# Split-operand buffers placed at multiples of 256 bytes, all others at multiples of 64

**Profiler page.** The page is one execution under the profiler, slowest core; times in us unless marked ns, Lnnn a source line. Parts: engine busy times, 40 slices in busy tenths (PEclk is TensorE's granted clock), DMA queues, the critical chain, the costliest instruction groups (busy, mean ns, idle before and its releaser), DMA issues.

```text
span 1503.4 us, 24649 instructions
## 1 busy us (share of the span) xinstructions
PE 1452.4 (97%) x9704; PEld 1264.1 (84%) x9704; DVE 1172.4 (78%) x1247; ACT 900.8 (60%) x843; POOL 74.4 (5%) x109
## 2 busy tenths in 40 slices
PE   6999999999999999989999999999999999999995
PEld 5999889999998999867888888888878888888874
DVE  2557877666577668868789889898898898988987
ACT  2647555333334765556677776776767767767764
POOL 3100000000000100014000000000000000000000
PEclk9999999999999999998999999999999999999998
DMA  9995387644544734465899999999999999999997
GB/s 336 362 328 161 100 306 265 212 142 139 169 145 165 231 127 151 157 230 176 321 362 360 349 374 343 365 361 343 373 342 356 372 344 365 360 345 359 346 363 273
DMA packets 220615, 423.82 MB, mean 282 GB/s; under 512 B 8159, under 2 KB 80009, under 8 KB 220502
## 3 DMA queue, kind: packets, MB, share of 16 engines
q1 hardware_dynamic: 215670, 405.46, 76.9%
q0 software_dynamic: 4832, 16.79, 3.4%
HBM read 414.09 MB, written 8.13 MB: 281 GB/s over the span
## 4 chain that ended last, share of the span: by engine, by line
PE 78%; DVE 7%; ACT 3%; issue 2%; DMA 1%; POOL 0%; DVEq 0%; ACTq 0%; POOLq 0%
PE bank L840 16%; PE bank L842 16%; PE bank L841 16%; PE bank L843 7%; PE bank L844 7%; PE bank L845 7%; PE bank L1436 1%; PE bank L1011 1%; DVE w_lo L1989 1%; PE bank L862 1%; ACT w_hi L1590 1%; DMA raw_ring<-in_e_down_dram 1%; DVE w_lo L1980 1%; PE bank L1491 1%; PE bank L1492 1%
## 5 line engine op out<-in xcount | busy, mean ns | idle before, releaser
L1989 DVE TENSOR_TENSOR w_lo<-raw_ring,w_hi 128x2048 fp32r<-128x2048 f32 x261 | 597.6, 2291 | 88.3 <-ACT w_hi L1682 87.4
L1682 ACT ACTIVATE w_hi<-raw_ring 128x2048 fp32r<-128x2048 f32 x262 | 502.8, 1919 | 229.7 <-PE bank L842 206.7
L840 PE MATMUL bank<-w_hi,xg_hi 128*128 128x512 f32 (+1 forms) x768 | 295.9, 385 | 4.9 <-DVE xg_lo L2539 3.4
L842 PE MATMUL bank<-w_hi,xg_lo 128*128 128x512 f32 (+1 forms) x768 | 290.7, 379 | 0.0
L841 PE MATMUL bank<-w_lo,xg_hi 128*128 128x512 f32 (+1 forms) x768 | 290.5, 378 | 0.0
L843 PE MATMUL bank<-act_hi,w_hi 128*128 128x320 f32 x704 | 221.7, 315 | 0.7 <-issue 0.5
L844 PE MATMUL bank<-act_lo,w_hi 128*128 128x320 f32 x704 | 217.6, 309 | 0.0
L845 PE MATMUL bank<-act_hi,w_lo 128*128 128x320 f32 x704 | 217.5, 309 | 0.0
L1980 DVE TENSOR_TENSOR w_lo<-raw_ring,w_hi 128x2048 fp32r<-128x2048 f32 x65 | 148.5, 2287 | 63.0 <-ACT w_hi L1590 62.9
L840 PEld LDWEIGHTS bank<-w_hi,xg_hi 128*128 128x128 f32 x768 | 145.5, 189 | 30.9 <-DVE xg_lo L2539 3.6
L842 PEld LDWEIGHTS bank<-w_hi,xg_lo 128*128 128x128 f32 x768 | 145.4, 189 | 29.5
(11 more groups left out here) (403 smaller groups left out, 1885.5 us busy)
## 6 DMA issues: line engine op xcount, KB each, us to landing
raw_ring<-in_e_up_dram SPq DMA_DIRECT2D x89, 1024.0 KB, 5.5
raw_ring<-in_e_gate_dram SPq DMA_DIRECT2D x88, 1024.0 KB, 5.6
raw_ring<-in_e_down_dram SPq DMA_DIRECT2D x88, 1024.0 KB, 5.5
raw_ring<-in_w_ada_dram SPq DMA_DIRECT2D x24, 1024.0 KB, 9.4
raw_ring<-in_w_in_dram SPq DMA_DIRECT2D x24, 1024.0 KB, 7.9
raw_ring<-in_w_ff_gate_dram SPq DMA_DIRECT2D x11, 1024.0 KB, 5.5
raw_ring<-in_w_ff_up_dram SPq DMA_DIRECT2D x11, 1024.0 KB, 5.4
raw_ring<-in_w_ff_down_dram SPq DMA_DIRECT2D x11, 1024.0 KB, 4.8
```

The source lines that it names most:

```text
L840: pe.matmul(out, xh, wh, start=start, stop=False)
L842: return pe.matmul(out, xl, wh, start=False, stop=stop)
L1682: act.activation(w_hi[:, (NSPLIT + i) % SPL, :], moe_raw(i % NR), ACT.Copy).then_inc(hi_ready.sem, 1)
L1989: dve.tensor_tensor(w_lo[:, r, :], moe_raw(i % NR), w_hi[:, r, :].bitcast(F32), ALU.subtract).then_inc(lo_ready.sem, 1)
```

**Old kernel.**

- median of 3 runs: 1505.6 us (1505.44 to 1507.34)
- profiled execution, own time: 1505.16 us
- its span in the trace: 1503.4 us
- mean granted TensorE clock: 0.987 of 2.4 GHz
- HBM read / written: 414.09 MB / 8.13 MB
- `w_lo` of an expert chunk (VectorE, 261 of them): 2291 ns each
- `w_hi` of an expert chunk (ScalarE, 262 of them): 1919 ns each
- matmuls with 320 moving columns of `act`, `y`, `tok`: 3 x 704, 3 x 96, 3 x 80; 308 to 315 ns each

**Reference program.**

```python
D_MODEL, SEQ, DEPTH, DEC_BATCH, DEC_SEQ, D_FF, N_EXPERTS, TOP_K = 1024, 256, 2, 8, 8, 2816, 8, 2

def swiglu(h, wg, wu, wd):
    return einsum('btf,fd->btd', silu(einsum('btd,df->btf', h, wg)) * einsum('btd,df->btf', h, wu), wd)

for l in range(DEPTH):
    h = x * (1.0 + sc1) + sh1
    y = token_mixer(h, ...)              # h @ w_in, gMLP and HGRN2, mix @ w_out
    x = layer_norm(ALPHA * x + gt1 * y, ln1_w[l], ln1_b[l])
    h = x * (1.0 + sc2) + sh2
    f_out = swiglu(h, ...) if l % 2 == 0 else moe_swiglu(h, ...)   # 8 experts, 2 per token
    x = layer_norm(ALPHA * x + gt2 * f_out, ln2_w[l], ln2_b[l])
```

**Patch.** The helper through which all buffers in the on-chip memory are made gets one more argument: buffers of type float32r (the split operands) start at multiples of 256 bytes, all others at multiples of 64. Sizes, order and all instructions stay; only start addresses move.

```diff
--- before.py
+++ after.py
@@ -176,7 +176,7 @@
 
     with ExitStack() as ctx:
         def sb(name, shape, dt=F32, c=ctx):
-            return c.enter_context(nc.sbuf_tensor(name, shape, dt))
+            return c.enter_context(nc.sbuf_tensor(name, shape, dt, align_bytes=256 if dt == F32R else 64))
 
         def signal(name, per=1, base=0):
             return Signal(ctx.enter_context(nc.semaphore(name)), per, base)
```

**Outcome.** Run time went down by 0.92%.

The changed kernel takes 1492.3 us (1491.5 to 1492.8, 4 runs) against 1505.8 us (1505.4 to 1507.3, 4 runs): a ratio of 0.9908, 95% interval 0.9890 to 0.9925. It is faster by 13.6 us, where no change was forecast.

What follows compares the result with a forecast made beforehand. The prediction took TensorE to bound the kernel almost everywhere, with DMA queues nearly full in the expert stage. Its sum was 1505.6 - 0 = about 1505.5 us, range 1501.5 to 1508.5 us.

Steps and rivals of the forecast that it cites:

- The sum: Whole kernel: 1505.6 - 0 = about 1505.5 us, no gain from moving buffers.
- TensorE bounds the kernel, and no instruction changes: Almost everywhere: TensorE busy 97% of the span, 78% of the chain; the change only moves buffers.
- The splits on VectorE and ScalarE: DVE's and ACT's splits: claimed to be off the path.
- one rate at two placements speaks against the address: Matmuls of 320 and 512 columns: both 0.459 ns a column at different residues, so address not the cause.
- The comparison itself: `y_hi` moving at 224 (320 columns, 1.47 us per ten) against `w_hi` moving at 128 (512 columns, 2.35 us).
- The strongest way to slower: 2640 matmuls of 320 columns: operand reads at one residue collide, 3 ns each, +8 us, 1514 us; slower by over 0.2% 0.08.
- the case for faster: Dense stage: 2640 matmuls times 13 ns, 35 us, about 1470 us; experts little, DMA share 0.98; one chance in ten.

**Why the prediction was wrong.**

**The cause of the measured outcome.** It is the distance between the start addresses of the two operands that TensorE reads in the expert matmuls with 512 moving weight columns, taken modulo 256 bytes. There it streams the weights while, in the records, it already loads the next stationary operand. The kernel before had the weights at 128 and the stationary operands at 224 modulo 256; the changed kernel has both at 0. Whenever the two have the same residue modulo 256, whichever it is (0, 128 and 224 were tried), one such matmul follows the last after 228 ns instead of 234 ns. With nothing moved but the stationary operands of the experts, to the residue of the weights, such a matmul followed after 227.6 ns and the kernel ran at 0.9913 (0.9892 to 0.9934) of the time before, against 0.9908 (0.9890 to 0.9925) for the whole change. That alignment to 256, or to 64, has no part in it is shown by two kernels with all split operands at 128 and at 224 modulo 256: they ran at 0.9899 (0.9883 to 0.9916) and 0.9925 (0.9901 to 0.9948). Why a shared residue helps was not measured, and that the two reads disturb each other is a guess from their overlap.

**The sum, as it should have been.** 2,976 matmuls times 6.0 ns (234.1 less 228.1) are 17.9 us. Of these, 1.8 us come back as longer waits between such matmuls: all their distances together fell by 16.1 us only. The other matmuls of the stage take 2.4 us more: 0.75 us with 256 weight columns (121.7 ns where it was 119.7), 1.13 us in the transposes and 0.56 us in the scatter matmuls, waits between them included. To rounding that leaves the 13.6 us by which the stage became shorter.

**What held: TensorE bounds the kernel, and no instruction changes.** The chain that ended last still lies to 77% on TensorE, and the instruction counts are the same. The splits on VectorE and ScalarE, which the prediction put off the path, take the same time at both placements: 2291 and 2292 ns, 1919 and 1920 ns. VectorE has 7% of the chain before and 6% after, so they are nearly off it, not wholly.

**The step that failed: one rate at two placements speaks against the address.** The prediction compared matmuls of 320 columns, whose moving operand starts at 224 modulo 256, with matmuls of 512 columns, whose moving operand starts at 128. Both took 0.459 ns a column, 10% over the 0.417 ns of the granted 2.4 GHz, and it concluded that the address has no part. The reading of the rate was right, and it even holds at a third width. The conclusion was not. In the kernel before, the time beyond the columns at 2.4 GHz grows with the columns; in the changed kernel it is about the same for each matmul (mean start to start inside a run of matmuls of one kind):

| moving columns | at 2.4 GHz, ns | before, ns | over | after, ns | over |
|---|---|---|---|---|---|
| 256 (`xg` stationary) | 106.7 | 117.7 | 11.0 | 119.6 | 12.9 |
| 320 (`act` moves) | 133.3 | 146.7 | 13.4 | 146.7 | 13.4 |
| 512 (`aT` stationary) | 213.3 | 234.3 | 21.0 | 227.1 | 13.8 |

So an equal share lost at two widths did not say what the same matmul does at another placement. At 320 columns both placements give 146.7 ns. With 512 columns the kernel before lost about 7 ns more than the changed one, and with 256 columns 2 ns less.

**The comparison itself was of the wrong things.** It set the start of one moving operand against that of another, with other stationary operands, shapes and stages. What counts is the moving against the stationary operand, and in both kinds of matmul that it compared these lie 96 bytes apart, with the signs reversed. Two kinds of matmul in the kernel before do have one residue for both operands. The scatter matmuls (`GT` moves, `y_hi` and `y_lo` are stationary, all at 224) move 320 columns and stand mostly 146 or 147 ns apart. The gather matmuls (`G` moves, `tok_hi` and `tok_lo` are stationary, all at 224) move 256 columns and where they follow closely stand mostly 120 ns apart. None with 512 columns does, and only these gained, so no row of before could have shown the gain.

**The strongest way to slower had the sign wrong.** The prediction feared that two operands at one residue would collide and cost 3 ns a matmul. With 320 columns, where it priced the collision, nothing moved (147 ns in both), and with 512 columns one residue is the fast case. A grain of it is there: with 256 weight columns the distance went from 119.7 to 121.7 ns, and with the weights alone moved it was 118.8 ns.

**The stage was wrong in the case for faster.** It put the gain, if there was one, at 35 us in the dense stage and gave the experts little because the DMA share was 0.98 there. The first 690 us did not move (687.2 and 687.6 us to the first expert matmul), and all 13.6 us came from the experts. The DMA followed: 350 to 356 GB/s in the steady part, at a share of 0.98 and 0.99. A share of 0.98 was no ceiling for a gain of this size; the waits of ScalarE's split for TensorE (203.0 us before, 173.2 us after) said that there was slack, while those for the gate weights' DMA rose from 9.3 to 19.1 us.

**The two reads, and the other engines.** The Trainium skill ("SBUF — State Buffer", section "Who interferes with whom") gives TensorE two read ports, one for the moving operand and one for the weight load, and calls them independent; it adds that "PE and ACT never wait on anyone". By that rule the distance of the two operands would change nothing. The measurement decides otherwise here: moving only the stationary operand took the 512-column matmuls from 234.1 to 227.6 ns. It agrees with the rule in so far as the other engines seem to have no part: in the few distances in which the trace has neither VectorE nor ScalarE at work the mean was 233.7 ns before (14 of them) and 227.0 ns after (13).

**What stays open.** Differences of 0, 96, 128 and 224 bytes modulo 256 were tried, no others. That 256 is the modulus is supported by two things: a difference of 128 gave only part of the gain (232.5 ns), and in the changed kernel `xg0` and `xg1` lie at differences of 256 and 0 modulo 512 from the weights and both show the short distance (mean 228.9 ns from 800 to 870 us, with `xg0`, and 228.8 ns from 1300 to 1400 us, with `xg1`). Distances between these were not tried. The runs also do not tell whether it is the stationary operand of the same matmul that counts or that of the next one, which is loaded meanwhile: in the experts nearly always both have the same residue.

**What to carry to other kernels.**

Where TensorE bounds a kernel with long streams of load-and-multiply pairs, look at the start addresses of the stationary and the moving operand of the same matmul modulo 256 bytes, and try making them equal with a pad; here it was worth 6 ns of 234 with 512 moving columns, nothing with 320, and a loss of 2 ns with 256. A loss of the same share at several widths (10.3%, 10.0% and 9.8% here) does not rule the layout out. Only traces in which the same matmul stands at two layouts do.

**What the runs showed of the hardware that was not expected.**

- The distance between two 512-column matmuls is not noise around a mean but a repeating pattern. In the down projections of the kernel before, twelve in a row stood at 238, 229, 231, 231, 238, 237, 231, 234, 235, 234, 231, 238 ns, and the next chunk gave the same twelve numbers.
- With one residue for both operands the stream settles. After the scatter matmuls the first ones of a chunk stand at 235, 232, 231 ns, and then nearly all at 226 to 228 ns (medians of 49 such places). These start-up distances are the same to within 1 ns with all split operands at 0, at 128 and at 224, which also says that the common residue itself does not matter. With only the stationary operands of the experts moved to 128, while the scatter's operands stay at 224, the first three stand at 228, 227, 227 ns: the start-up is gone, and this kernel has the shortest gap (227.6 ns). Why was not looked into.
- The two halves of a placement do not add. The weights alone gave 0.9 ns, the rest alone 1.6 ns, both 6.0 ns.
- The transposes and the other short matmuls did not gain: four 128-column transposes in a row stood 108 or 109 ns apart before and after.
